# Attention scores by position class, and token factors from the diagonal, in a fused block on eight cores

## The edit

The 128 queries of a core are sorted by their position modulo 4 into classes of 32 (order 0, 2, 1, 3). For group 1 a query is scored against the keys of its own parity and one shared block, for group 2 against the keys of its own class, each into its own rows of one PSUM bank. The score row has 768 columns (384 + 256 + 128) where it had 1280. The value blocks are taken from every second or fourth column to match. The sorted order is undone when the head output is rounded. The token factors no longer come from TensorE: VectorE multiplies a 128-column piece of `rstd` with the identity and sums along the row, ten times, between the conv inputs.

```diff
@@ -51,12 +51,22 @@
 CONV_EACH = NEAR_EACH - CONV_FROM
 SPAN = ((NEAR, TOKENS), (P, 4 * P), (0, 4 * P))
 BLOCKS = tuple((hi - lo) // P for lo, hi in SPAN)
-KEYS = sum(hi - lo for lo, hi in SPAN)
-KEY_AT = (0, 384, 768, KEYS)
-
-TOKEN_BLOCKS = (0, P, 2 * P, 3 * P, NEAR, NEAR + P, NEAR + 2 * P)
-FIRST_BLOCK = (4, 1, 0)
-OWN_BLOCK = 3
+SCORED = (3 * P, 2 * P, P)
+KEYS = sum(SCORED)
+KEY_AT = (0, 3 * P, 5 * P, KEYS)
+
+
+CLASSES = 4
+IN_CLASS = P // CLASSES
+CLASS_ORDER = (0, 2, 1, 3)
+OLDER = slice(P, OWN)
+VALUE_COLUMNS = (tuple(slice(NEAR + b * P, NEAR + (b + 1) * P) for b in range(3)),
+                 (slice(P, OWN, 2), slice(P + 1, OWN, 2), slice(OWN, OWN + P)),
+                 tuple(slice(c, 4 * P, CLASSES) for c in CLASS_ORDER))
+TOKEN_BLOCKS = VALUE_COLUMNS[2] + VALUE_COLUMNS[1] + VALUE_COLUMNS[0]
+FIRST_BLOCK = (7, 4, 0)
+OWN_BLOCK = 6
+TOKEN_FROM = (0, 0, 0, 2, 3, 4, 5, 7, 10)
 
 
 CHUNKS = (4, 4, 3, 3, 4, 4)
...
@@ -427,6 +440,12 @@
 
         def flat(ap):
             return ap.rearrange("p a b -> p (a b)")
+
+        def in_order(ap):
+            return ap.rearrange("p (t b c) -> p c b t", b=2, c=2)
+
+        def in_classes(ap):
+            return ap.rearrange("p (c b t) -> p c b t", b=2, c=2)
 
         def raw_slot(d):
             n = SLOT[d]
...
@@ -569,7 +588,7 @@
 
 
             pool.wait_ge(prep_ready, 2 * KT)
-            pool.wait_ge(rstd_ready, 3)
+            pool.wait_ge(rstd_ready, 2)
             own = slice(OWN, OWN + P)
             p.tensor_copy(own_hi[:, :, :], h_hi[:, :, own].bitcast(F32)).then_inc(own_made, 1)
             p.tensor_copy(own_lo[:, :, :], h_lo[:, :, own].bitcast(F32)).then_inc(own_made, 1)
...
@@ -745,7 +764,7 @@
                     if g == 2:
                         pe.wait_ge(prep_ready, KT + k + 1)
                     for b in range(BLOCKS[g]):
-                        t = slice(SPAN[g][0] + b * P, SPAN[g][0] + (b + 1) * P)
+                        t = VALUE_COLUMNS[g][b]
                         first, end = products(bank(banks[b]), (h_hi[:, k, t], h_lo[:, k, t]),
                                               weights(s, cols(kk, 512)), k == 0, k == KT - 1)
                         if kk == 0 and b == 0:
...
@@ -760,11 +779,7 @@
 
 
             pe.wait_ge(down_added, N_DOWN1)
-            statistics(1, lambda h: bank(4 + h)[:, 0:PART])
-            for b, t in enumerate(TOKEN_BLOCKS):
-                end = pe.matmul(bank(4)[:, PART + b:PART + b + 1], acc[:, t:t + P], mean_ones[:, 0:1],
-                                start=True, stop=True)
-            end.then_inc(mean_ready, 1)
+            statistics(1, lambda h: bank(4 + h)[:, 0:PART]).then_inc(mean_ready, 1)
 
             for d in range(KT):
                 end = pe.transpose(bank(6 + d // 4)[:, cols(d % 4)], x_t[:, d, OWN:OWN + P], ident)
...
@@ -778,7 +793,7 @@
                     if i == 0:
 
                         pe.wait_ge(prep_ready, 2 * KT)
-                        pe.wait_ge(rooted, 4)
+                        pe.wait_ge(rooted, 3)
                     elif i == 1:
                         pe.wait_ge(x_own_made, 2)
                     else:
...
@@ -793,7 +808,7 @@
             value_slab(2, 3, (0, 1, 2, 3))
 
             def wait_read(what, count):
-                pe.wait_ge({"q": q_made, "q_t": q_t_made, "k": k_made}[what], count)
+                pe.wait_ge({"q": q_made, "q_t": q_t_made, "k": k_made}[what], 2 * count if what == "q_t" else count)
 
             def wait_unit(n):
 
...
@@ -860,7 +875,7 @@
                 if m == 0:
 
                     pe.wait_ge(k_made, SLOTS * GROUPS)
-                    pe.wait_ge(q_t_made, GROUPS)
+                    pe.wait_ge(q_t_made, 2 * GROUPS)
                 elif m == 1:
 
                     pe.wait_ge(biased, GROUPS)
...
@@ -869,12 +884,19 @@
                     pe.wait_ge(v_made, sum(BLOCKS))
                 else:
 
-                    pe.wait_ge(p_t_made, 3)
+                    pe.wait_ge(p_t_made, 2)
                     pe.wait_ge(a_ready, 1)
-                for g in range(GROUPS):
-                    end = pe.matmul(bank(SCORE_BANKS[m][g])[:, 0:BLOCKS[g] * P], q_t[g][:, m, :], k_t[g][:, m, :],
-                                    start=True, stop=True)
-                    end.then_inc(scores_ready, 1)
+                near, middle, far = (bank(b) for b in SCORE_BANKS[m])
+                pe.matmul(near[:, 0:3 * P], q_t[0][:, m, :], k_t[0][:, m, :], start=True, stop=True).then_inc(scores_ready, 1)
+                for c in range(2):
+                    rows = cols(c, 2 * IN_CLASS)
+                    pe.matmul(middle[rows, 0:P], q_t[1][:, m, rows], k_t[1][:, m, c:2 * P:2], start=True, stop=True)
+                pe.matmul(middle[:, P:2 * P], q_t[1][:, m, :], k_t[1][:, m, 2 * P:3 * P], start=True, stop=True).then_inc(
+                    scores_ready, 1)
+                for n, c in enumerate(CLASS_ORDER):
+                    rows = cols(n, IN_CLASS)
+                    end = pe.matmul(far[rows, 0:P], q_t[2][:, m, rows], k_t[2][:, m, c:4 * P:CLASSES], start=True, stop=True)
+                end.then_inc(scores_ready, 1)
 
             def turn_weights(m):
 
...
@@ -893,14 +915,17 @@
 
             def attend(m):
                 pe.wait_ge(v_made, sum(BLOCKS))
-                pe.wait_ge(p_t_made, 3 * (m + 1))
-                n = 0
-                for g in range(GROUPS):
-                    for b in range(BLOCKS[g]):
-                        end = pe.matmul(bank(WEIGHT_BANKS[m][0])[:, 0:P], v_tok[g][:, b, cols(m)], p_t[:, cols(n)],
-                                        start=(n == 0), stop=(n == KEYS // P - 1))
-                        n += 1
-                end.then_inc(o_ready, 1)
+                pe.wait_ge(p_t_made, 2 * (m + 1))
+                dst = bank(WEIGHT_BANKS[m][0])
+                for b in range(3):
+                    pe.matmul(dst[:, 0:P], v_tok[0][:, b, cols(m)], p_t[:, cols(b)], start=(b == 0), stop=False)
+                for c in range(2):
+                    rows = cols(c, 2 * IN_CLASS)
+                    pe.matmul(dst[:, rows], v_tok[1][:, c, cols(m)], p_t[:, cols(3)][:, rows], start=False, stop=False)
+                for n in range(CLASSES):
+                    rows = cols(n, IN_CLASS)
+                    pe.matmul(dst[:, rows], v_tok[2][:, n, cols(m)], p_t[:, cols(5)][:, rows], start=False, stop=False)
+                pe.matmul(dst[:, 0:P], v_tok[1][:, 2, cols(m)], p_t[:, cols(4)], start=False, stop=True).then_inc(o_ready, 1)
 
             def rows_slab(s, left, banks, start, stop, done):
 
...
@@ -946,7 +971,7 @@
             gate_slabs(0, 6, 8)
 
             pe.wait_ge(conv_step, CONV_STEPS)
-            pe.wait_ge(p_t_made, 6)
+            pe.wait_ge(p_t_made, 4)
             channel_mean(y_mean_ready)
             attend(1)
             turn_weights(2)
...
@@ -961,7 +986,7 @@
             gate_slabs(1, 5, 8)
 
 
-            pe.wait_ge(p_t_made, 9)
+            pe.wait_ge(p_t_made, 6)
             for k in range(SLOTS):
                 pe.wait_ge(a_ready, k + 1)
                 rows_slab(S_ATTN + k, (a_hi[:, k], a_lo[:, k]), YA_BANKS, k == 0, k == SLOTS - 1, ya_ready)
...
@@ -1246,8 +1271,6 @@
             for h in range(2):
                 a.activation(rstd[:, h * PART:(h + 1) * PART], bank(4 + h)[:, 0:PART], ACT.Sqrt,
                              bias=eps[:, :]).then_inc(rooted, 1)
-            a.activation(tok_rstd[:, :], bank(4)[:, PART:PART + len(TOKEN_BLOCKS)], ACT.Sqrt,
-                         bias=eps[:, :]).then_inc(rooted, 1)
             act.wait_ge(x_turned, 1)
             for h in range(2):
                 a.activation(x_own[:, h * 512:(h + 1) * 512], bank(6 + h), ACT.Copy).then_inc(x_own_made, 1)
...
@@ -1265,7 +1288,7 @@
                 act.wait_ge(u_scaled, 2 * i + 1)
                 a.activation(u_gate[:, i % 2], u_gate[:, i % 2], ACT.Sigmoid).then_inc(u_gated, 1)
             at_slab(S_V[2][3])
-            act.wait_ge(rstd_ready, 3)
+            act.wait_ge(token_made, len(TOKEN_BLOCKS))
             keep_values(2, 0)
 
             def keep_queries(g):
...
@@ -1281,8 +1304,10 @@
 
             def keep_turned_queries(g):
                 act.wait_ge(q_turned, g + 1)
-                a.activation(q_t[g][:, :, :], bank(4 + Q_T_UNIT[g]).rearrange("p (m t) -> p m t", m=SLOTS),
-                             ACT.Copy).then_inc(q_t_made, 1)
+                turned = bank(4 + Q_T_UNIT[g]).rearrange("p (m t b c) -> p m t b c", m=SLOTS, b=2, c=2)
+                sorted_q = q_t[g][:, :, :].rearrange("p m (c b t) -> p m t b c", b=2, c=2)
+                for c in range(2):
+                    a.activation(sorted_q[:, :, :, :, c], turned[:, :, :, :, c], ACT.Copy).then_inc(q_t_made, 1)
 
 
             keep_queries(0)
...
@@ -1307,15 +1332,15 @@
                              scale=denom[:, m:m + 1]).then_inc(p_ready, 1)
 
             def keep_turned_weights(m):
-                for n in range(3):
+                for n in range(2):
```

(66 more changed lines are left out.)

## The computation

```python
x = x + 0.5 * swiglu(rmsnorm(x) , ffn1)           # width 1024, hidden 2816
h = rmsnorm(x)
u, q, k, v, g_conv, g_attn = split(h @ w_in)
y_conv = conv_module(u)                            # GLU, causal depthwise 31 taps, LayerNorm, swish, 1024x1024
for g, (window, dilation) in enumerate(((128, 1), (512, 4), (2048, 16))):   # 4 heads of 128 each
    # query t sees keys t - dilation*j, j = 0 .. window/dilation, bias -slope*dilation*j
    out[g], lse[g] = softmax_attention(q[g], k[g], v[g])
attn = sum(softmax(lse over g) * out) @ attn_w_out
x = x + (sigmoid(g_conv) * y_conv + sigmoid(g_attn) * attn) @ w_o
x = x + 0.5 * swiglu(rmsnorm(x), ffn2)
return rmsnorm(x)
```

## Where the time went without the edit

| | |
|---|---|
| measured, median of three | 847.17 us |
| the profiled execution's own time | 846.68 us |
| its span, slowest core | 844.7 us |
| TensorE matmul busy | 834.6 us, 99% |
| VectorE busy | 673.0 us, 80% |
| ScalarE busy | 395.7 us, 47% |
| GpSimd busy | 27.3 us, 3% |
| chain that ended last | TensorE 91%, VectorE 4%, ScalarE 2%, DMA 1% |
| granted TensorE clock, slowest core | 0.997 |

### One profiled run, no edit

The page is one execution under the profiler, slowest core; times in us unless marked ns, Lnnn a source line. Parts: engine busy times, 40 slices in busy tenths (PEclk is TensorE's granted clock), DMA queues, the critical chain, the costliest instruction groups (busy, mean ns, idle before and its releaser), DMA issues.

```text
span 844.7 us, 12426 instructions; the slowest of 8 cores (841.3 to 844.7 us)
## 1 busy us (share of the span) xinstructions
PE 834.6 (99%) x4942; PEld 788.5 (93%) x4942; DVE 673.0 (80%) x988; ACT 395.7 (47%) x492; POOL 27.3 (3%) x23
## 2 busy tenths in 40 slices
PE   8999999999999999999999999999999999999997
PEld 7999999999999999999999989988997888988886
DVE  4889987756677677775776976967999997999997
ACT  5534343413323324431443344465224579788885
POOL 0000000000000000000000431100000000000000
PEclk9999999999999999999999999999999999999999
DMA  8320231411322322151115124458332399999992
GB/s 243 109 99 1 100 88 63 150 50 50 100 64 87 100 63 88 50 151 50 50 54 196 51 100 181 151 201 253 114 130 100 122 310 312 300 344 342 345 331 87
DMA packets 21225, 122.07 MB, mean 145 GB/s; under 512 B 2480, under 2 KB 2864, under 8 KB 9392
## 3 DMA queue, kind: packets, MB, share of 16 engines
q1 hardware_dynamic: 20016, 118.57, 41.9%
q10 hardware_dynamic: 1008, 2.19, 0.8%
q0 software_dynamic: 144, 0.52, 0.3%
HBM read 120.74 MB, written 0.52 MB: 144 GB/s over the span
## 4 chain that ended last, share of the span: by engine, by line
PE 91%; DVE 4%; ACT 2%; DMA 1%; issue 1%; SPq 0%; DVEq 0%; ACTq 0%
PE ps L594 11%; PE ps L596 11%; PE ps L595 11%; PE ps L682 10%; PE ps L685 9%; PE ps L686 9%; PE ps L628 9%; PE ps L624 8%; PE ps L626 8%; DVE w_lo L1463 2%; DMA raw<-w_slabs 1%; PE ps L875 1%; PE ps L900 1%; ACT w_hi L1145 1%; PE ps L890 0%
## 5 line engine op out<-in xcount | busy, mean ns | idle before, releaser
L1131 ACT ACTIVATE w_hi<-raw 128x1024 fp32r<-128x1024 f32 (+2 forms) x112 | 101.1, 908 | 158.9 <-PE ps L682 62.7
L1454 DVE TENSOR_TENSOR w_lo<-raw,w_hi 128x1024 fp32r<-128x1024 f32 (+2 forms) x112 | 115.7, 1039 | 45.4 <-ACT w_hi L1131 44.7
L1145 ACT ACTIVATE w_hi<-raw 128x1024 fp32r<-128x1024 f32 x88 | 92.2, 1057 | 81.6 <-PE ps L594 77.5
L1463 DVE TENSOR_TENSOR w_lo<-raw,w_hi 128x1024 fp32r<-128x1024 f32 x88 | 107.7, 1237 | 19.8 <-ACT w_hi L1145 19.0
L624 PE MATMUL ps<-f_hi,w_hi 128*128 128x352 f32 x352 | 112.2, 321 | 0.0
L626 PE MATMUL ps<-f_lo,w_hi 128*128 128x352 f32 x352 | 112.1, 321 | 0.0
L682 PE MATMUL ps<-h_hi,w_hi 128*128 128x352 f32 x288 | 92.7, 322 | 0.0
L685 PE MATMUL ps<-h_lo,w_hi 128*128 128x352 f32 x288 | 92.6, 322 | 0.0
L686 PE MATMUL ps<-h_hi,w_lo 128*128 128x352 f32 x288 | 92.5, 321 | 0.0
L628 PE MATMUL ps<-f_hi,w_lo 128*128 128x352 f32 x352 | 85.0, 323 | 0.0
L594 PE MATMUL ps<-h_hi,w_hi 128*128 128x288 f32 (+2 forms) x224 | 71.7, 320 | 0.0
(11 more groups left out here) (224 smaller groups left out, 1771.5 us busy)
## 6 DMA issues: line engine op xcount, KB each, us to landing
raw<-w_slabs SPq DMA_DIRECT2D x59, 1024.0 KB, 5.5
raw<-w_slabs SPq DMA_DIRECT2D x18, 768.0 KB, 6.5
key_raw<-w_slabs SPq DMA_DIRECT2D x12, 1024.0 KB, 21.1
late_raw<-w_slabs SPq DMA_DIRECT2D x10, 1024.0 KB, 19.7
last_raw<-w_slabs SPq DMA_DIRECT2D x6, 1024.0 KB, 26.3
raw<-w_slabs SPq DMA_DIRECT2D x20, 256.0 KB, 5.1
later_raw<-w_slabs SPq DMA_DIRECT2D x3, 1024.0 KB, 22.2
value_raw<-w_slabs SPq DMA_DIRECT2D x2, 1024.0 KB, 14.6
```

The costliest lines, as they stand in the source:

```text
L1131: a.activation(ringed(w_hi, first, n, wide), staged(d, at, n, wide), ACT.Copy).then_inc(granule_rounded, n)
L1454: v.tensor_tensor(ringed(w_lo, first, n, wide), staged(d, at, n, wide), ringed(w_hi, first, n, wide).bitcast(F32), ALU.subtract).then_inc( ...
L1463: v.tensor_tensor(ring_slab(w_lo, s), raw_slab(s), ring_slab(w_hi, s).bitcast(F32), ALU.subtract).then_inc(slab_split, 1)
```

## Forecast, written ahead of the run

The prediction took TensorE to bound the kernel: 847.2 us, less 3.2 for transposes (1.6) and token factor products (1.6), plus 0.7 for a late weight split and strided operands, gives 844.7 us, range 842 to 849.5.

## On the chip

New time over old: 1.0065, so slower.

The changed kernel takes 852.57 us (median) where the kernel before takes 847.17 us; the ratio on the same chip is 1.0065 with a 95% interval of 1.0051 to 1.0079. It is slower by 0.65%, some 5.5 us, and lies outside the range. In some executions of either kernel one die ran at a lower granted clock, in the profiled one of the changed kernel too (cores 6 and 7), so the ratio leaves such executions out and cores 3 and 5 are read here, whose mean granted clock was 0.998.

What follows compares the result with a forecast made beforehand.

Steps and rivals of the forecast that it cites:

- the premise that only TensorE work that disappears, or a new wait of TensorE, can move the end: Whole kernel: TensorE is busy 834.6 of 844.7 us, so shorter softmax steps on VectorE and ScalarE by themselves buy nothing.
- TensorE bounds the kernel: Wherever the change acts: TensorE is busy in all 10 us of the window shown, with no wait named there.
- A late weight split: On VectorE, already 9.79 us busy in 10: five added token factors fall there, and a late split makes TensorE wait.
- Transposes: Attention heads on TensorE: four of ten transposes a head go, sixteen in all at 0.10 us, saving 1.6 us.
- Token factors: On TensorE: the seven one-column products, 14 passes, go and save 1.6 us.
- Attend: Attend products on TensorE: still ten a head; narrower passes are limited by their weight load, so narrowness saves nothing.
- Scores: Score products on TensorE: still 1280 columns a head, each product only filling fewer rows, so hardly any time goes.
- Strided weight loads: Value products: weights load from columns two or four apart, 144 passes; the allowance of +0.7 us includes strided operands.
- the VectorE risk: Ten token factors added on VectorE, 0.35 us each, 3.5 us; a resulting TensorE wait shares the +0.7 us allowance.
- the strongest way to the other side: Value products: loads slowing from 0.11 to 0.33 us add 14 us, about 858 us; slower by over 2%: chance 0.05.
- The term of +0.7 us: Allowance for TensorE waiting on a late weight split and for the strided operands, +0.7 us together.

## Afterwards

### Why the prediction was wrong

The forecast was 844.7 us, faster by 2.5; measured were 852.57 us, slower by 5.5 (ratio 1.0065, interval 1.0051 to 1.0079).

**The main cause of the outcome is where the operands lie, not what the kernel computes.** The diff shortens one buffer and lengthens another, and by that moves `h_hi`, `h_lo`, `t_hi`, `f_hi`, `own_hi` and other large buffers behind them by 992 bytes, to 32 bytes past a multiple of 64, where `h_hi` and `t_hi` had lain on a multiple of 128 and `f_hi` and `own_hi` on one of 64. With 992 bytes of padding that put them back, the changed kernel took 845.70 us, ratio 0.9979 to the kernel before (interval 0.9968 to 0.9989): 6.9 us less than without the padding. The kernel before with 64 bytes of padding took 851.17 us (ratio 1.0041, interval 1.0024 to 1.0057), and with 32 bytes it had the slow passes of the changed kernel, 1560 in 250 us of the first feed-forward part where it has 1574 unmoved, and took 856.2 us against 850.1 on cores 0 to 3 at the same granted clock.

**The step that failed is the premise that only TensorE work that disappears, or a new wait of TensorE, can move the end.** It took the duration of an unchanged pass for fixed. It is not: 512-column passes went from 227 to 233 ns, and in the first feed-forward part the mean went from 158.8 to 160.3 ns. With TensorE busy 99% of the span nothing absorbs that. 4.5 us of the loss arise in the first feed-forward part, before any changed instruction of TensorE.

**That TensorE bounds the kernel was right**, and so no part of the shorter softmax rows on VectorE and ScalarE showed in the time. A late weight split, feared because of ten new token factors on VectorE, did not come, though a factor took 0.50 us and another 0.08 to read its sum where the forecast had 0.35. A new wait of TensorE did come at another place, 0.4 us once, and the forecast did not have it: the third head's scores wait for ScalarE to store the last values.

**Transposes: right by their work.** Forecast -1.6 us for sixteen fewer; a head's transposes went from 1.01 to 0.58 us, so 4 x 0.43 = 1.7 us. But 0.4 us of it, behind the first head's transposes, went into that wait.

**Token factors: right.** Fourteen one-column passes are gone, 1.6 us by their group's busy time and 1.5 us by their starts.

**Attend: right.** Forecast as unchanged, since narrow passes cost what wide ones of up to 128 columns cost. It took 2.23 us a head both before and after.

**Scores: nearly right.** Forecast as unchanged because the columns are the same in number, 1280 a head. They are cut into sixteen passes instead of six. To the first wide pass behind them a head went from 1.75 to 2.10 us, but that pass is recorded ahead of its work by differing amounts; to the second one it went from 2.38 to 2.45 us (648.39 to 650.77, and 653.29 to 655.74), 4 x 0.07 = +0.3 us.

**Strided weight loads: the mechanism was there, not the size.** The forecast priced them with the VectorE risk at +0.7 us, and a tripled load at 14 us as the strongest way to the other side. With the operands at their old addresses, passes with weights from every fourth column took about 8.5 ns more (227.3 to 236.7 in the first 48), over 96 passes 0.8 us; the 72 passes of group 1, two thirds of them from every second column, took 3.6 ns more (227.9 to 231.5), 0.3 us. The term of +0.7 us was mis-sized: loads and wait together made 1.5.

The Trainium skill, "SBUF — State Buffer", section on the DMA port swizzle, states lines of 16 bytes and says that four fp32 can be strided over for free. The trace does not agree: a stride of four fp32 costs those 8.5 ns in a pass. By the same lines of 16 bytes a move by 32 or by 64 bytes would change nothing, since every start is a multiple of 16; both moves were measured to slow the passes of `h`, and the measurement decides.

**The sum of the touched parts** is -1.7 (transposes) - 1.5 (token factors) + 0.3 (scores) + 0.4 (the wait) + 1.1 (strided loads) = -1.4 us. With the addresses restored the same passes of core 3 lie 1.3 us earlier behind the attention part than ahead of it, measured against the kernel before, and core 5 shows the same 1.3. The whole time gives the ratio 0.9979, which is -1.8 us with an interval of -2.7 to -0.9. So of the 8 us by which the forecast missed, some 1 lies in the touched parts and some 7 in the addresses.

**What stays open** is why the place matters, and no simple rule fits all of it. In passes of 512 columns, a start 32 bytes past a multiple of 64 gave 233 ns; a multiple of 64 that is not one of 128 gave 233 ns for `h` as weights and 229 ns for `h` as the moving operand and for `own_hi`; a multiple of 128 gave about 227 ns. Between the two cases of weights there is a difference in the address, 192 bytes past a multiple of 256 for `h_hi` and 64 past one for `own_hi`, but no run was made to test it. Narrower passes do not follow: the feed-forward passes of `f_hi` and `f_lo` were faster 64 bytes past a multiple of 128 (158.9 ns) than on one (160.0), and 256-column passes got 1 ns faster in the changed kernel. And the kernel before with 32 bytes added shows 384-column passes of 176.7 ns on three cores and 173.3 on five, at the same addresses and the same granted clock, so something besides the address has a part there, the timing between engines perhaps; this is not shown. No run separated the loads of weights from the moving reads by themselves, or from the writes of other engines.

### What to carry to other kernels

In a kernel that TensorE bounds, compare the distance of starts of unchanged wide passes before and after: here a difference of 6 ns in 227 outweighed all that the change did. A diff that alters the size of a small buffer moves all behind it; pad it so that the large matmul operands keep their addresses, and a change of the algorithm is timed and not a change of addresses. Which address is best is a matter to try: a multiple of 128 bytes was best for the 512-column passes here and not for the 352-column ones of `f_hi`. Where the cost of a short block is read from starts, go on to the second pass behind it, as the first can be recorded too early. In this kernel, the change with 992 bytes of padding is a gain of 0.2%, and without them a loss of 0.65%.

### What the hardware showed that was not expected

- A shift of 32 bytes in SBUF costs 6 ns in a 512-column pass (227 to 233) and 1.5 ns in the mean feed-forward pass (158.8 to 160.3), while 288-column passes stay at 133.3 ns. A shift by 64 bytes cost 3.5 us over the kernel (ratio 1.0041).
- With 32 bytes added to the kernel before it is the same whether the operand is the moving one or the weights: keys of group 2 227.4 to 233.3, values of group 0 226.7 to 233.4 ns.
- One and the same program ran its 384-column passes at 176.7 ns on three cores and at 173.3 ns on five.
- Score passes that fill 32 output rows start in fours, within 20 ns of each other. Eight of them take 0.57 us to the next start, or 0.69 us with the 0.11 us by which the next wide pass is late: 86 ns each, less than the 109 to 112 ns of a pass that fills 128 rows with 32 to 128 columns.
